# Chunk attention's scores over a head's own 64 rows, from one copy of the queries

**Trace summary.** One profiled execution on the slowest core, in us unless ns is written; L12 is line 12 of the kernel. 1 busy time (PEld: TensorE's weight loads), 2 busy tenths in 40 slices (PEclk: granted clock), 3 DMA queues, 4 the chain that ended last, 5 costly groups with the idle time before them and its releaser, 6 DMA issues.

```text
span 3396.3 us, 47981 instructions; the slowest of 8 cores (3369.0 to 3396.3 us)
## 1 busy us (share of the span) xinstructions
PE 3193.6 (94%) x15426; PEld 1464.9 (43%) x15426; DVE 1530.8 (45%) x2018; ACT 1542.5 (45%) x2207; POOL 165.4 (5%) x308
## 2 busy tenths in 40 slices
PE   0999999999998898879999999999999999999998
PEld 0344444444443455444444443444444444444443
DVE  2422444444435777664544545555523333333332
ACT  1311234234334676778888889322323322332231
POOL 0000000000001111110000000000000000000000
PEclk9999999999999999999999999999999999999999
DMA  9454343453335333456424241676541011101100
GB/s 228 107 102 140 115 109 83 129 134 80 113 114 159 90 99 89 113 131 209 127 82 123 69 139 35 205 238 206 155 162 50 13 38 50 50 10 41 50 25 26
DMA packets 153380, 359.73 MB, mean 106 GB/s; under 512 B 33329, under 2 KB 57137, under 8 KB 142898
## 3 DMA queue, kind: packets, MB, share of 16 engines
q1 hardware_dynamic: 139890, 274.33, 25.5%
q0 software_dynamic: 13248, 82.32, 10.9%
HBM read 302.84 MB, written 132.65 MB: 128 GB/s over the span
## 4 chain that ended last, share of the span: by engine, by line
PE 84%; DMA 6%; DVE 3%; ACT 3%; issue 2%; SPq 0%; POOL 0%; DVEq 0%; ACTq 0%; POOLq 0%
PE ps L877 20%; PE pss L892 15%; PE pss L877 10%; PE pss L992 6%; PE pss L1069 6%; PE ps L1084 6%; PE ps L842 5%; PE pss L842 4%; PE ps L912 3%; PE ps L1102 3%; PE pss L929 2%; ACT pM L1387 2%; PE pss L912 1%; PE ps L1008 1%; DMA x<-xT 1%
## 5 line engine op out<-in xcount | busy, mean ns | idle before, releaser
L877 PE MATMUL ps<-hT,w 128*128 128x512 bf16 x3360 | 745.5, 379 | 1.1 <-DVE actT L1523 1.1
L1387 ACT ACTIVATE pM<-pss 128x1024 bf16<-128x1024 f32 x576 | 532.1, 951 | 81.0 <-PE pss L1069 58.6
L892 PE MATMUL pss<-actT,w 128*128 128x512 bf16 x2464 | 536.2, 379 | 0.0
L877 PEld LDWEIGHTS ps<-hT,w 128*128 128x128 bf16 x3360 | 328.3, 98 | 398.1 <-issue 1.6
L892 PEld LDWEIGHTS pss<-actT,w 128*128 128x128 bf16 x2464 | 240.9, 98 | 290.0
L877 PE MATMUL pss<-hT,w 128*128 128x512 bf16 x1568 | 356.1, 381 | 5.3 <-DVE actT L1523 4.3
L1265 ACT ACTIVATE sg<-ps 128x512 f32<-128x512 f32 x210 | 125.4, 597 | 500.6 <-PE ps L877 479.0
L1523 DVE TENSOR_TENSOR actT<-sg,ps 128x512 bf16<-128x512 f32 x210 | 144.2, 687 | 439.4 <-PE ps L877 419.4
L1084 PE MATMUL ps<-pM,vp 128*128 128x512 bf16 (+3 forms) x1152 | 324.0, 362 | 13.6 <-DVE oAs L1718 10.0
L1069 PE MATMUL pss<-qc,kc 96*128 96x512 bf16 (+4 forms) x1152 | 325.1, 364 | 10.5 <-ACT pM L1387 6.9
L1712 DVE RECIPROCAL rA<-ps 64x512 f32<-64x512 f32 x64 | 214.7, 3354 | 176.2 <-PE ps L1084 175.3
(11 more groups left out here) (154 smaller groups left out, 3353.3 us busy)
## 6 DMA issues: line engine op xcount, KB each, us to landing
wbf<-wsrc POOLq DMA_DIRECT2D x23, 1024.0 KB, 9.7
xa<-x1T SPq DMA_DIRECT2D x88, 256.0 KB, 4.4
xb<-adaw SPq DMA_DIRECT2D x32, 512.0 KB, 4.9
gaD<-gst POOLq DMA_DIRECT2D x64, 256.0 KB, 2.5
gA<-gaD SPq DMA_DIRECT2D x64, 256.0 KB, 5.7
x2T<-xa SPq DMA_DIRECT2D x64, 256.0 KB, 2.7
aw<-adaw SPq DMA_DIRECT2D x12, 1024.0 KB, 18.5
w<-wsrc POOLq DMA_DIRECT2D x11, 1024.0 KB, 23.3
```

The lines of the kernel that those rows point to most:

```text
L877: i = e.matmul(ps[:, :], lhsT=W1[:, w0 + k * 256 + 128 * half:w0 + k * 256 + 128 * half + 128], rhs=hTk(k), start=k == 0, stop=k == 7)
L892: i = e.matmul(PS[4 + m % 2][:, :], lhsT=W2[:, m * FF + j * 128:m * FF + (j + 1) * 128], rhs=act(j), start=j == 0, stop=j == JF - 1)
L1387: e.activation(out=pM[x % 3][:, 0:cols], in_=SS[x % 2][:, 0:cols], func=AF.Exp, scale=SCALE_MLA).then_inc(SM["p_set"], 1)
```

**Old kernel.**

- time, median of 3 (lowest to highest): 3405.01 us (3397.77 to 3406.72)
- the profiled execution, its own time: 3397.82 us
- its span, slowest core (all cores): 3396.3 us (3369.0 to 3396.3)
- PE busy: 3193.6 us (94%), 15426 matmuls
- ACT busy: 1542.5 us (45%)
- DVE busy: 1530.8 us (45%)
- granted TensorE clock, all cores: 0.993 to 0.995

**Reference program.**

```python
CHUNK = 64; CA_HEADS = 8; CA_HEAD_DIM = 64; CA_LEFT_CHUNKS = 8
CA_BAND = CA_LEFT_CHUNKS + 1

def chunk_attention(q, k, v, rel_bias):
    """Each chunk attends to its own chunk and the previous CA_LEFT_CHUNKS chunks."""
    ...
    s = jnp.einsum('bnqhd,bnkhd->bnhqk', q, kb).astype(jnp.float32) * CA_HEAD_DIM ** -0.5
    ...
    s = s + bias[None, None]
    ...
    s = jnp.where(valid[None, :, None, None, :], s, NEG_INF)
    p = jax.nn.softmax(s, axis=-1).astype(vb.dtype)
    o = jnp.einsum('bnhqk,bnkhd->bnqhd', p, vb)
    return o.reshape(B, S, CA_WIDTH)
```

**Patch.** The scores of a head contract over the 64 rows (0 to 63 or 64 to 127) that hold that head's keys and queries. The queries of a pair are kept once, 128 rows by 512 columns, as they come from PSUM: one copy by ScalarE in place of two, a tile of half the columns, no zeros, and so no memset and no semaphore for it.

```diff
-        qz = at("qz", 8 * 512, BF16, M_W2 + 12288)
+        qc = at("qc", 4 * 512, BF16, M_W2 + 12288)
...
             def chunk_scores(t, n):
 
                 h, b = n // n_banks(t), n % n_banks(t)
-                i, N = h // 2, ca0(t) + n
+                i, N, r0 = h // 2, ca0(t) + n, h % 2 * 64
...
                 for dk, s0, nb, c0 in parts:
                     k0 = i * 1536 + (4 * t + dk) % 12 * 128
-                    last = e.matmul(PS[N % 3][:, c0:c0 + 128 * nb], lhsT=cak[:, k0:k0 + 128],
-                                    rhs=qz[:, h * 512 + 128 * s0:h * 512 + 128 * (s0 + nb)], start=True, stop=True, skip_group_check=True)
+                    last = e.matmul(PS[N % 3][:, c0:c0 + 128 * nb], lhsT=cak[r0:r0 + 64, k0:k0 + 128],
+                                    rhs=qc[r0:r0 + 64, i * 512 + 128 * s0:i * 512 + 128 * (s0 + nb)], start=True, stop=True, skip_group_check=True)
                 last.then_inc(SM["cs_full"], 1)
...
                     i, bank = int(name[1]), sum_bank(t, name)
-                    if t == 0:
-                        e.wait_ge(SM["qz_set"], 1)
-                    else:
+                    if t > 0:
                         e.wait_ge(SM["cs_full"], ca0(t - 1) + n_banks(t - 1) * (2 * i + 2))
                     e.wait_ge(SM["pj_full"], SUM_NO[t, name] + 1)
-                    e.copy(out=qz[0:64, 1024 * i:1024 * i + 512], in_=bank[0:64, :])
-                    e.copy(out=qz[64:128, 1024 * i + 512:1024 * i + 1024], in_=bank[64:128, :]).then_inc(SM["pj_a"], 1)
+                    e.copy(out=qc[:, 512 * i:512 * i + 512], in_=bank[:, :]).then_inc(SM["pj_a"], 1)
...
-            e.memset(qz[:, :], 0.0).then_inc(SM["qz_set"], 1)
             e.wait_ge(SM["bias_exp"], 8)
```

More of the change, by code:

```diff
@@ L282, in build_program @@
             "pos_in", "rope_u", "rope_k", "rope_f", "rope_s", "rope_out",
-            "qz_set", "one_set", "mask_in", "qm_in1",
+            "one_set", "mask_in", "qm_in1",
             "sq_set", "sf_set", "add_set", "stat_mid", "stat_full", "ln_set", "rs_set", "hn_set", "hT_set", "fin_set", "hs_set",
```

**Forecast.** The prediction took TensorE to set the pace in chunk attention. It summed 3405 us, plus 62 for row-count changes, minus 9 for the single copy, to 3458 us, and predicted 3455 us, range 3392 to 3540.

**After the run.** The edit cost 1.0% of the run time.

The changed kernel is slower: a ratio of 1.0102 to the kernel before, 95% interval 1.0081 to 1.0124, or about 3440 us against 3405 us. A second measurement, beside one of the experiments, gave a ratio of 1.0066 (1.0039 to 1.0094). The undisturbed executions took 3434.59, 3438.25 and 3442.56 us; three others, in which the cores of one die ran at a lower clock, took 3591.53 to 4051.16 us and are left out of the ratio.

The account below looks back on a forecast made before the run.

Parts of the forecast that it names:

- the sign: Whole kernel: predicted slower, chance 0.62, against 0.20 for within 0.3% and 0.18 for faster.
- The price of a change: TensorE in chunk attention: each of 624 changes between 64 and 128 rows costs 0.1 us, 62 us in all.
- Nearly all on the path: Chunk attention: the row changes' cost on TensorE, bounded at 34 to 165 us, adds almost wholly to the kernel's time.
- At most 9 us: Chunk attention: dropping the second query copy gives back up to 0.58 us at each of TensorE's 15 waits.

**Why the prediction was right on the sign, and where its sum was off.**

The main cause of the slowdown is that scores of 64 contracted rows stand between matmuls of 128 rows, and TensorE pays about 0.094 us at each of the 624 changes; part of that is hidden in its waits, and in the last tile a low clock brings the hidden part out. With only the row count changed the kernel was slower by a ratio of 1.0139 (1.0099 to 1.0179) and the stage of chunk attention 40.3 us longer; with 96 rows instead of 64 in the changed kernel the cost was gone (ratio 0.9979, and 0.22 us instead of 0.32 from the scores to the weighted sum); with the scores of an item in two parts around the weighted sum, which adds 502 changes and no other work, the stage grew by another 48.6 us. (The stage is the time from the first to the last score matmul of chunk attention, 440.5 us before; its eight tiles are numbered 0 to 7.)

- **The price of a change.** The prediction put it at 0.1 us, between 54 and 264 ns. It measured 96 ns on the way to 64 rows and 92 ns on the way back, and TensorE's busy time grew by 7.8 us in a tile of 40 items. The timeline shows it at the weight load: before, it starts 0.21 us ahead of its matmul, behind the projection; at a change it starts with the matmul. The Trainium skill, TensorEngine Tiling (Array Packing), Key Properties, says that a change of the tiling mode drains TensorE. The trace agrees in so far as each change has a price, 96 and 92 ns, and 96 rows have none; what the array does in that time it does not show.
- **"Nearly all on the path" failed.** The prediction let the whole price of the changes add to the time, since TensorE sets the pace. 624 x 0.094 = 59 us are paid, but not all are seen. In tile 3 TensorE was idle for 5.3 of 57.2 us, and this took up 4.4 us of the 7.8. In tiles 0 to 6 the 64 rows alone, with the two copies kept, added 31.4 us (437.2 less 405.8) of 272 x 0.188 = 51 us; the rest went into waits that were there. That TensorE is the busiest engine at 92% does not make every microsecond of it count: the 8% was made of waits for ScalarE and VectorE, which shrank as TensorE came later. Once they were used up, further changes counted in full: 480 more of them in tiles 1 to 6 cost 46.1 us, 0.096 us each.
- **"At most 9 us" from the single copy was too small.** Alone, with the scores over all 128 rows, it shortened the stage by 15.3 us (440.5 to 425.2). The estimate took 0.58 us off each of 15 waits for the second copy. Those waits fell from 15.0 to 4.0 us, which is 11 us, and the waits for VectorE's copies of the values, which it had not counted, from 17.9 to 13.4 us. Why the latter shrink wasn't taken apart.
- **The clock was missed.** The sum had no term for it. The last tile has next to no projections, and before the change TensorE was busy there for 24.7 of 34.2 us, so at full clock its 40 x 0.188 = 7.5 us of changes had room in idle time. It took 42.7 us: after 9 to 10 us of it the granted clock fell to 0.50 and stayed there for 44 to 48 us. As far as the traces show, the loss takes both, the low clock and the changes. At the low clock an item takes TensorE 0.85 us with 128 rows, which 40 times would be 34 us (an estimate; no run had the low clock all through with 128 rows), no more than the tile took; with 64 rows it takes 1.08 us, and 40 times the difference of 0.23 us is 9 us. With that tile alone put back to 128 rows it took 33.3 us, and the stage 8.4 us less. That the changes alone are hidden at full clock is shown for the first 14 items, on the one core whose clock held that long: of their 14 x 0.188 = 2.6 us, 0.7 us was seen. For the rest of the tile it is argued from the idle time.

The sum as it should have been, for the stage: 64 rows +40.3 us (31 in tiles 0 to 6, 9 in the last, of the changes at the low clock), single copy -15.3 us, together +25.0; measured +28.6 us, which fits that the copy's gain and the hidden part of the changes draw on the same idle time. The forecast of 3455 us was 15 us above the 3440 us of the measured ratio because the changes were counted in full, which outweighed the missed clock. The rest of the 35 us lies outside the stage, in a start of it that varies by 20 to 40 us from core to core with the same work; no run isolates it, and the second measurement, 1.0066, puts the whole at 22 us with the stage as long as in the first (468.0 us, median of the cores, against 468.5).

**What to carry to other kernels.**

Where matmuls alternate at full rate, contracting over 64 rows instead of zero-padded 128 saves no matmul time and costs about 0.19 us for each visit to the 64-row matmuls; keep the padding, or have few visits (that 64-row matmuls gathered together escape the cost was not tried). Price such a cost in a stage's idle time first: read TensorE's waits in the stage, and count as lost only what exceeds them. Then look at the part of the stage where TensorE has least to do: a low clock there can bring the hidden cost out again, 9 of the 40 us here. And before an experiment is priced by a number of changes, count them in the order in which the matmuls run: two parts that stand side by side make no change between them.

**What the runs showed of the hardware.**

- Contracting over 96 rows between matmuls of 128 is free (216 ns behind a 512-column matmul, as with 128 rows); over 64 rows it costs 96 ns on entry and 92 ns on return, for rows 0 to 63 and rows 64 to 127 alike.
- At the granted clock of 0.50 (1.2 GHz) an item of scores and weighted sum took 0.85 us with 128-row scores and 1.08 us with 64-row ones: 0.11 us for each of the two changes.
- In the last tile the clock fell to 0.50 in kernels of either kind, but came back after 3.4 us with 128-row scores (four of eight cores with the single copy, two of eight with the last tile alone at 128 rows) and 96-row ones (seven of eight); in the kernel before it didn't fall within the tile. With 64-row scores it stayed low to the end of the tile, 41 to 48 us in all.
- Busy time as the profile shows it does not tell which of the two happens: with 64-row scores TensorE had been busy for 7.12 of the 8.7 us before the fall, with 128-row ones for 6.00 of 8.60 us, and then in all of the low stretch in both (34.70 of 34.70 us and 3.40 of 3.40 us). Whether the half-used rows or the changes keep the clock down was not tried apart.
